# A hybrid decoder layer with expert retrieval: the first expert rows' copies, the last chunk's steps, the delta products, Gelu's table and the modulation rows are placed differently

## The chip, the cores and the metric

One core of one Trainium2 chip runs the whole layer. The metric is the device time of the kernel in microseconds, as the median of several runs. The engines are PE (matrix products), ACT (functions of one argument and copies out of PSUM), DVE (vector work), POOL (here it only issues copies) and SP (it only issues copies). The 16 DMA engines of the core carry the copies of all queues.

## The reference, cut to what matters

```
h    = rmsnorm(x) * (1 + sc1) + sh1
proj = h @ w_in              # feeds window attention, gated DeltaNet and two gates
o_d  = gated DeltaNet, 512 tokens as a chain of chunks, state S carried from one to the next
mrg  = sigmoid(g_a) * (o_att @ w_att_out) + sigmoid(g_b) * (o_d @ w_delta_out)
x    = x + gt1 * rmsnorm(mrg @ w_out)
h2   = rmsnorm(x) * (1 + sc2) + sh2
s    = (h2 @ w_query) . sub_keys           # 8 heads, 2 halves, 128 keys each
best 16 of 16 x 16 sums per head           # 16 experts of 16384 for each token and head
u, v = expert_u[idx], expert_v[idx]        # one row of 1024 of each, per token, head, expert
f    = sum(softmax(best) * gelu(h2 . u) * v)
x    = x + gt2 * rmsnorm(f)
```

The sizes are 512 prompt tokens and 8 sample tokens, 1024 channels, float32. `sh1 ... gt2` (the modulation) are six rows of 1024, the same for all prompt tokens.

## The kernel before

The 512 prompt tokens lie in four tiles of 128 tokens, the 8 sample tokens in a fifth. The first part, some 510 us, computes the modulation, the projections, attention, the DeltaNet and, for the first token tile alone, the merge, the output projection, `h2` and the first keys' search.

The second part is a loop over 260 ticks (`TICKS`). A unit is one head of one token tile, and a unit of prompt tokens has 8 ticks. Each tick handles two of the 520 gathers: a gather is an indirect copy, issued by POOL, of 128 expert rows of 2048 numbers (u and v side by side, 1 MB) into one of 7 ring slots (`SLOTS`). In gather n's order of use, DVE multiplies the u half with the tokens' `h2` (`dots_done`), ACT applies Gelu (line 809) and makes a diagonal matrix from it (line 813, `diag_ready`), and PE multiplies this with the v half (line 1454), which frees the slot (`ring_used`). POOL issues gather n as soon as slot n % 7 is free. So every engine has the same list of ticks, and between the steps of a tick each runs a piece of other work, the function `woven(i)`, at ticks that are written by hand in tables: the merge of the other token tiles, their output projection (`mix`), their two normalisations (`NORMAL`, `SECOND`), their queries, and the search of the keys for the unit after next (`search`, pieces 0 to 4).

PE and ACT hand results over by two PSUM banks in turn (`abank`, the class `Ring`): PE can fill a third only when ACT has emptied the first, and each engine takes its work strictly in program order. Some slots of the expert ring lie on memory of the first part: slot 3 on `Wc`, which the last chunk's `new_values(3)` reads, and slots 4 to 6 on the products `ATc` and the convolution results `ct`, which the last chunk's `carried(3)` and `query_products(3)` read. POOL's gathers 3 and later therefore wait for a semaphore of that chunk.

At the end of the first part stand, in the code before: the last chunk's `carried(3)`, `squares`, `root_o` (a square root on ACT), `normed` and `outputs(3)`, the queries 6 and 7 and the second block of scores. The delta products of the other token tiles (`other_deltas`, 8 of them) come at ticks 0 to 7, one each; the last chunk's `gated(3)`, which they need, at tick 0.

The modulation rows `gt1`, `sh2`, `sc2` and `gt2` are needed in all 128 partitions. SP copies them from DRAM with each row read 128 times: for the first token tile `v_first`, before the loop; for the others `v_later` (three copies, line 1528) and `v_g2` (one copy, line 1534), in the loop.

SP's queue also brings the weight blocks of 512 KB (line 1481), each when a place is free.

## Time and profile before

| | |
|---|---|
| median of 3 runs | 1899.26 us (1898.06 to 1901.24) |
| the profiled execution's own time | 1901.7 us |
| its span, first to last instruction | 1899.9 us |
| PE busy | 1445.7 us (76%) |
| DVE busy | 1249.1 us (66%) |
| ACT busy | 675.8 us (36%) |
| bytes moved by DMA | 645.41 MB, 555.82 MB of them on POOL's queue |
| mean granted TensorE clock | 0.829 |

The profiled execution lies 2.4 us above the median. A busy share is a mean over a first part that PE fills and a loop in which the copies run without a pause; it says little of either. The time of the profile's rows counts from the span's start.

### The profile page before, as it was taken

How to read it: one execution, taken by the hardware profiler on the slowest of the kernel's cores; microseconds unless marked ns; L12 is line 12 of the kernel's file. 1: busy time of each engine (PE TensorE's matmuls, PEld its weight loads, DVE VectorE, ACT ScalarE, POOL GpSimd, SP SyncE). 2: the span in 40 equal slices, each digit the busy share in tenths (PEclk: the TensorE clock that was granted, in tenths of full speed). 3: DMA queues.
4: the chain of work that ended last, by engine and by line, in shares of the span. 5: the costliest groups of instructions: out<-in, count | busy, mean ns of one | idle time of the engine just before them, and what ended most of it. 6: DMA issues, size and time to landing. Idle time of an engine off the chain costs nothing.

```text
span 1899.9 us, 22885 instructions
## 1 busy us (share of the span) xinstructions
PE 1445.7 (76%) x7702; PEld 673.0 (35%) x7702; DVE 1249.1 (66%) x2815; ACT 675.8 (36%) x1746; POOL 619.9 (33%) x590
## 2 busy tenths in 40 slices
PE   9999899999988879488777566755666665666665
PEld 4777678888734445133222111110110110000100
DVE  2077644776776656947767676676766777766765
ACT  3045444411344534634423332342322233322223
POOL 1100000000134434353445444445444444444442
PEclk9999999899999989699988776677666777776665
DMA  9533333213699999999999999999999999999997
GB/s 355 160 121 114 114 133 124 69 34 126 236 376 421 421 410 422 408 398 415 423 421 424 424 424 424 423 414 424 424 420 422 420 413 415 424 421 420 422 417 311
DMA packets 100453, 645.41 MB, mean 340 GB/s; under 512 B 11778, under 2 KB 11930, under 8 KB 32325
## 3 DMA queue, kind: packets, MB, share of 16 engines
q0 software_dynamic: 76912, 555.82, 70.8%
q1 hardware_dynamic: 23232, 88.04, 12.7%
q8 instruction: 61, 1.00, 0.2%
q14 instruction: 56, 0.46, 0.1%
q10 hardware_dynamic: 192, 0.09, 0.0%
HBM read 638.73 MB, written 6.18 MB: 339 GB/s over the span
## 4 chain that ended last, share of the span: by engine, by line
DMA 38%; PE 38%; DVE 8%; ACT 8%; issue 6%; POOL 1%; another core or an unknown queue 1%; ACTq 0%; DVEq 0%; SPq 0%; POOLq 0%
DMA arena<-in_euv,consts 38%; PE abank L840 21%; PE fsum L1454 4%; PE dbank L840 4%; PE dbank L1454 4%; DVE arena L2154 4%; ACT consts L813 2%; ACT arena L463 1%; ACT small L809 1%; POOL arena L446 1%; PE abank L1363 1%; ACT L720 1%; DMA arena<-in_wstream 1%; ACT L809 1%
## 5 line engine op out<-in xcount | busy, mean ns | idle before, releaser
L2154 DVE CUSTOM_DVE_ANT_0 arena<-arena 128x1024 f32<-128x1024 f32 x520 | 634.0, 1224 | 405.8 <-DMA arena<-in_euv,consts 402.2
L446 POOL DMA_INDIRECT arena<-in_euv,consts x520 | 586.9, 1129 | 766.9 <-PE fsum L1454 372.5
L840 PE MATMUL abank<-arena 128*128 128x256 f32 (+4 forms) x2400 | 529.6, 380 | 12.5 <-ACT arena L463 6.6
L1454 PE MATMUL dbank<-arena,consts 128*32 128x512 f32 x1024 | 355.2, 856 | 220.2 <-ACT consts L813 215.9
L840 PEld LDWEIGHTS abank<-arena 128*128 128x128 f32 (+1 forms) x2400 | 395.1, 190 | 163.2 <-issue 64.9
L1454 PE MATMUL fsum<-arena,consts 128*32 128x512 f32 x1024 | 295.1, 785 | 186.7 <-ACT consts L813 185.0
L809 ACT ACTIVATE small<-small 128x1 f32<-128x1 f32 x520 | 105.0, 202 | 697.4 <-DVE small L2154 684.0
L1454 PEld LDWEIGHTS dbank<-arena,consts 128*32 128x32 f32 x1024 | 41.7, 125 | 498.3 <-ACT consts L813 483.2
L463 ACT ACTIVATE arena<-abank 128x512 f32<-128x512 f32 (+5 forms) x228 | 111.4, 489 | 288.8 <-PE abank L840 268.3
L1454 PEld LDWEIGHTS fsum<-arena,consts 128*32 128x32 f32 x1024 | 37.5, 120 | 389.5 <-ACT consts L813 372.1
L813 ACT ACTIVATE consts<-arena,small 128x32 f32<-128x32 f32 x520 | 167.3, 322 | 17.2 <-ACT small L809 0.3
L840 PE MATMUL dbank<-arena 128*128 128x128 f32 (+5 forms) x552 | 85.4, 325 | 0.7 <-ACTq L636 0.7
L840 PEld LDWEIGHTS dbank<-arena 128*128 128x128 f32 (+1 forms) x552 | 72.2, 194 | 11.6 <-issue 5.6
L809 ACT ACT_TABLE_LOAD x50 | 64.2, 1283 | 3.7 <-DVE small L2154 2.0
L427 POOL DMA_DIRECT2D out_deltas<-arena x1 | 0.5, 539 | 169.7 <-DVEq L1789 169.7
L1683 DVE RECIPROCAL arena<-arena 128x520 f32<-128x520 f32 x8 | 27.2, 3403 | 37.6 <-ACTq L559 37.6
L463 ACT ACT_TABLE_LOAD x34 | 43.6, 1283 | 7.0 <-PE abank L840 4.9
L1654 DVE COPY arena<-arena 128x24 f32<-128x24 f32 x12 | 2.2, 180 | 64.7 <-ACTq L527 64.5
L2154 DVE DVE_READ_ACCUMULATOR2_ANT small<- 128x1 f32 x520 | 42.7, 82 | 0.0
L720 ACT ACT_TABLE_LOAD x32 | 41.1, 1283 | 1.3
L463 ACT ACTIVATE consts<-abank 128x32 f32<-128x32 f32 (+1 forms) x33 | 6.5, 197 | 96.1 <-PE abank L1363 67.3
L1376 PE MATMUL abank<-arena,consts 128*32 128x512 f32 x256 | 39.6, 669 | 1.1 <-ACT consts L463 0.8
(315 smaller groups left out, 1145.8 us busy)
## 6 DMA issues: line engine op xcount, KB each, us to landing
arena<-in_wstream SPq DMA_DIRECT2D x132, 512.0 KB, 4.5
arena<-in_euv,consts POOLq DMA_INDIRECT x520
arena<-in_wout SPq DMA_DIRECT2D x8, 1024.0 KB, 7.8
arena<-mod SPq DMA_DIRECT2D x7, 512.0 KB, 12.8
arena<-in_x SPq DMA_DIRECT2D x5, 512.0 KB, 6.8
arena<-in_sdel POOLq DMA_DIRECT2D x1, 2048.0 KB, 8.4
out_deltas<-arena POOLq DMA_DIRECT2D x1, 2048.0 KB, 11.9
out_yp<-arena SPq DMA_DIRECT2D x4, 512.0 KB
```

Of the source, the lines that this page charges most:

```text
L446: pool.indirect_dma_start(ring[n % SLOTS], None, I["euv"], bass.IndirectOffsetOnAxis(cur[:, u % 2, c:c + 1], 0)).then_inc(ring_in[n % SLOT ...
L463: step(A(dst, src, func, **kw), s.aring_free)
L720: A(gexp[r, :], best[r, :], ACT.Exp, bias=nbest[r, :], accum_out=gsum[r, :]).then_inc(s.gexp_ready, 1)
L809: step(A(gel[:, q % 2, place:place + 1], dot[:, q % 2, place:place + 1], ACT.Gelu), s.gelu_done)
L813: A(S[:, q % 2, place, :], E4g[:, u % 2, c0:c0 + 32], ACT.Copy, scale=gel[:, q % 2, place:place + 1]).then_inc(s.diag_ready, 1)
L840: return pe.matmul(out, lhsT, rhs, start=first, stop=last)
L1363: last = pe.matmul(b[32 * k:32 * k + 32, 8 * j:8 * j + 8], ident[:, 32 * j:32 * j + 32], pick[:, :, 4 * k:4 * k + 4], start=True, stop=Tru ...
L1376: last = pe.matmul(b[32 * k:32 * k + 32, :], ident[:, 32 * j:32 * j + 32], h2_all[t][:, g * 512:(g + 1) * 512], start=True, stop=True, ski ...
L1454: last = pe.matmul(out[e][to:to + 32, :], weighed, v, start=h == 0 and kk == 0, stop=h == PH - 1 and kk == 3, skip_group_check=True)
L1654: step(copy(us[:, :, 0:3], cst[:, m, :, :]))
L1683: step(recip(r, r))
L2154: TTR(uh, uh, rep[j] if t < NT else h2sb, 1.0, 0.0, ALU.mult, ALU.add, dot[:, n // NQ % 2, n % NQ:n % NQ + 1]).then_inc(s.dots_done, 1)
```

## The change

It makes these edits:

- POOL: gather 3 waits for the last chunk's new values instead of its squares; gathers 4 to 6, which waited for nothing more, wait until DVE has added that chunk's two `carried` products.
- DVE: `carried` and `squares` of the last chunk go from before the loop to tick 0, `normed` to tick 1, `gated` from tick 0 to tick 2.
- PE: the copies of `h2` for the first dots (`replicate`) go ahead of `carried(3)`; query 7 and the second scores go into tick 0, `outputs(3)` into tick 1, `replicate` 2 and 3 from ticks 0 and 1 to ticks 1 and 2. The 8 delta products go from ticks 0 to 7 to the ticks 2 to 7, two each at 6 and 7.
- ACT: a Gelu of one number stands ahead of the loop; the square root of the last chunk goes into tick 0.
- SP loads the 16 KB of modulation rows once, as 16 rows of 256 numbers, and no longer issues the three `v_later` copies and the `v_g2` copy. PE copies the rows into all partitions instead (`spread`: two products for 512 columns, with one column of the identity as the weights), ACT empties them; six at ticks 24 and 25, two at tick 48.

```diff
@@ POOL
                     if n == 3:
-                        pool.wait_ge(s.o_ready, NT)
+                        pool.wait_ge(s.vn_ready, NT)
+                    if n == 4:
+                        pool.wait_ge(s.S_ready, NT + 1)
@@ tables
-        OD_FROM, GATE_FROM, MIX_FROM = 0, 9, 26
+        GATE_FROM, MIX_FROM = 9, 26
+        OD_AT = {2: (0,), 3: (1,), 4: (2,), 5: (3,), 6: (4, 5), 7: (6, 7)}
+        SPREAD = {24: (0, 1, 2), 25: (3, 4, 5), 48: (6, 7)}
@@ ACT, ahead of the loop and in it
-            root_o(NT - 1)
-            first_query(6)
-            first_query(7)
-            scores(0, 1)
+            step(A(parts4[:, 4:5], parts4[:, 0:1], ACT.Gelu))
...
+                if i == 0:
+                    first_query(6)
+                    root_o(NT - 1)
                 woven(i - 1)
@@ ACT, woven
-                if i < 2:
-                    replicate(2 + i)
+                if i == 0:
+                    first_query(7)
+                    scores(0, 1)
+                if 1 <= i < 3:
+                    replicate(1 + i)
...
+                for c in SPREAD.get(i, ()):
+                    v = (v_later + [v_g2])[c // 2]
+                    empty(v[:, 512 * (c % 2):512 * (c % 2) + 512])
+                    act.sem_inc(s.later_ready, 1)
@@ PE
+            def spread(c):
+
+                b = aring.to_fill()
+                for q in range(2):
+                    row = 2 * c + q
+                    last = mm(b[:, 256 * q:256 * q + 256], consts[0:16, row:row + 1].to_broadcast([16, P]), mod_rows)
+                last.then_inc(s.aring_full, 1)
@@ PE, ahead of the loop
             new_values(3)
-            carried(3)
             replicate(0, 0)
             replicate(0, 1)
+            carried(3)
             first_query()
-            first_query()
-            scores(0, 1)
-            outputs(NT - 1)
@@ SP
+            sp.dma_start(mod_rows, bass.AP(tensor=I["mod"].tensor, offset=0, ap=[[256, 16], [1, 256]])).then_inc(s.mod_rows_in, 16)
...
-                if e == 0:
-                    for i, v in enumerate(v_later):
-                        sp.dma_start(v, bass.AP(tensor=I["mod"].tensor, offset=i * D, ap=[[0, P], [1, D]])).then_inc(s.mod_in_later, 16)
...
-            sp.wait_ge(s.h2_ready, 3)
-            sp.dma_start(v_g2, bass.AP(tensor=I["mod"].tensor, offset=3 * D, ap=[[0, P], [1, D]])).then_inc(s.g2_in, 16)
@@ DVE, ahead of the loop and in it
             decayed(3)
-            carried()
-            squares()
             gate_pattern(0)
-            normed(NT - 1)
...
                 if i == 0:
+                    carried()
+                    dve.sem_inc(s.S_ready, 1)
+                    squares()
+                if i == 1:
+                    normed(NT - 1)
+                if i == 2:
                     gated(NT - 1)
```

PE at the start of the loop, before. The first row is `new_values(3)`, the `dbank` x8 row `carried(3)`, L1376 `replicate`, the `skt` row the second scores, L1034 `outputs(3)`, L1454 the products of one tick's two gathers and 128x392 a delta product:

```order
L840 MATMUL abank<-arena 128x128 x4
L840 MATMUL dbank<-arena 128x128 x8
L1376 MATMUL abank<-arena,consts 32x512 x16
L840 MATMUL abank<-arena 128x128 x16
L840 MATMUL abank<-skt,arena 128x128 x4
L1034 MATMUL dbank<-consts,arena 128x128 x4
L1454 MATMUL fsum<-arena,consts 32x512 x4
L1376 MATMUL abank<-arena,consts 32x512 x8
L840 MATMUL abank<-arena 128x392 x4
L1454 MATMUL fsum<-arena,consts 32x512 x4
L1376 MATMUL abank<-arena,consts 32x512 x8
L840 MATMUL abank<-arena 128x392 x4
```

The same place in the change (L840 is L853 there, L1376 is L1397, L1034 is L1047, L1454 is L1481):

```order
L853 MATMUL abank<-arena 128x128 x4
L1397 MATMUL abank<-arena,consts 32x512 x16
L853 MATMUL dbank<-arena 128x128 x8
L853 MATMUL abank<-arena 128x128 x8
L1481 MATMUL fsum<-arena,consts 32x512 x4
L853 MATMUL abank<-arena 128x128 x8
L853 MATMUL abank<-skt,arena 128x128 x4
L1481 MATMUL fsum<-arena,consts 32x512 x4
L1047 MATMUL dbank<-consts,arena 128x128 x4
L1397 MATMUL abank<-arena,consts 32x512 x8
L1481 MATMUL fsum<-arena,consts 32x512 x4
L1397 MATMUL abank<-arena,consts 32x512 x8
```

The first gathers' products now stand ahead of a query, the scores and `outputs(3)`, and no delta product stands between the first three ticks' products.

DVE at the same place, before: `decayed` ends in the row with `delta<-delta,small`; `carried` and `squares` follow, the gate pattern (L2092), `normed` (L1962, L1963) and the first dot (L2154, two rows each):

```order
L1947 TENSOR_TENSOR delta<-delta,small 128x512
L1951 TENSOR_TENSOR delta<-delta,dbank 128x512
L1954 TENSOR_TENSOR arena<-arena,dbank 128x512
L1957 TENSOR_TENSOR arena<-arena 128x512
L1958 TENSOR_REDUCE small<-arena 128x4
L2092 TENSOR_TENSOR arena<-consts 128x512
L1962 RECIPROCAL small<-small 128x4
L1963 TENSOR_TENSOR arena<-arena,small 128x512
L2154 ISA arena,small<-arena 128x1024
```

And in the change (L1951 is L1974, L2154 is L2174, L2092 is L2115):

```order
L1970 TENSOR_TENSOR delta<-delta,small 128x512
L2115 TENSOR_TENSOR arena<-consts 128x512
L2174 ISA arena,small<-arena 128x1024
L2174 ISA small 128x1
L2174 ISA arena,small<-arena 128x1024
L2174 ISA small 128x1
L1974 TENSOR_TENSOR delta<-delta,dbank 128x512
L1977 TENSOR_TENSOR arena<-arena,dbank 128x512
L1980 TENSOR_TENSOR arena<-arena 128x512
L1981 TENSOR_REDUCE small<-arena 128x4
```

Dots 0 and 1 now stand ahead of the last chunk's four operations, and `normed`, which waits for ACT's square root, stands behind dots 2 and 3.

PE at ticks 24 and 25 in the change; the `onehot` rows are the six new `spread` products, and L1269 is the sample tokens' `mix` that opened tick 26 before, too:

```order
L1481 MATMUL fsum<-arena,consts 32x512 x4
L1384 MATMUL abank<-arena,consts 32x8 x16
L853 MATMUL abank<-onehot,consts 128x256 x6
L1481 MATMUL fsum<-arena,consts 32x512 x4
L853 MATMUL abank<-onehot,consts 128x256 x6
L1481 MATMUL fsum<-arena,consts 32x512 x4
L1269 MATMUL abank<-arena 8x64 x32
```

Before, these two ticks held no other work of PE than a unit's selection (L1384 here).

## Rows read from the trace of the kernel before

**Rows 1.** The page: DMA rate in 40 slices; DVE's dots, busy, idle before.

```profile
GB/s 355 160 121 114 114 133 124 69 34 126 236 376 421 421 410 422 408 398 415 423 421 424 424 424 424 423 414 424 424 420 422 420 413 415 424 421 420 422 417 311
...
L2154 DVE CUSTOM_DVE_ANT_0 arena<-arena 128x1024 f32<-128x1024 f32 x520 | 634.0, 1224 | 405.8 <-DMA arena<-in_euv,consts 402.2
```

**Rows 2.** Busy times by stretch; last: granted clock, DMA share, GB/s.

```profile
core 0: us, PE busy (x) PEld busy (x) DVE busy (x) ACT busy (x) POOL busy (x), PEclk, DMA share, GB/s
510.00:514.00 4.00, 3.18 (x34) 2.83 (x24) 2.61 (x4) 0.82 (x3) 2.65 (x4) 1.00 0.25 53
514.00:536.00 22.00, 19.23 (x133) 9.24 (x132) 17.92 (x51) 11.98 (x25) 8.67 (x8) 0.92 1.01 413
536.00:549.00 13.00, 10.61 (x71) 4.70 (x68) 9.72 (x31) 5.04 (x13) 4.26 (x4) 0.87 0.74 246
549.00:680.00 131.00, 110.56 (x587) 53.82 (x585) 87.08 (x214) 62.15 (x146) 57.10 (x49) 1.00 1.01 422
706.00:778.00 72.00, 55.26 (x492) 34.72 (x484) 47.78 (x106) 38.94 (x99) 28.90 (x25) 0.91 1.01 421
796.00:814.00 18.00, 10.79 (x53) 3.65 (x52) 16.26 (x29) 10.14 (x28) 9.39 (x8) 0.72 0.88 325
```

**Rows 3.** POOL's timeline: gathers 0, 4, 9 and 11 as issued.

```profile
510.94 1.35 POOL L446 DMA_INDIRECT arena<-in_euv,consts  x1 [0.28 <-POOL consts L435]
...
518.11 0.95 POOL L446 DMA_INDIRECT arena<-in_euv,consts  x1 [0.30 <-issue]
...
534.80 1.04 POOL L446 DMA_INDIRECT arena<-in_euv,consts  x1 [4.33 <-PE fsum L1454]
...
544.45 0.95 POOL L446 DMA_INDIRECT arena<-in_euv,consts  x1 [7.28 <-PE fsum L1454]
```

**Rows 4.** DVE's timeline at the start of the loop; L2154 are dots 0, 2, 4, 6.

```profile
513.29 0.69 DVE L1951 TENSOR_TENSOR delta<-delta,dbank 128x512 f32<-128x512 f32 x1 [1.19 <-PE dbank L840]
...
516.30 0.69 DVE L2092 TENSOR_TENSOR arena<-consts 128x512 f32<-128x512 f32 x1
520.11 0.18 DVE L1962 RECIPROCAL small<-small 128x4 f32<-128x4 f32 x1 [3.12 <-ACT small L640]
...
521.05 1.22 DVE L2154 CUSTOM_DVE_ANT_0 arena<-arena 128x1024 f32<-128x1024 f32 x1
...
526.95 1.20 DVE L2154 CUSTOM_DVE_ANT_0 arena<-arena 128x1024 f32<-128x1024 f32 x1
...
532.65 1.22 DVE L2154 CUSTOM_DVE_ANT_0 arena<-arena 128x1024 f32<-128x1024 f32 x1
...
537.54 1.22 DVE L2154 CUSTOM_DVE_ANT_0 arena<-arena 128x1024 f32<-128x1024 f32 x1
```

**Rows 5.** ACT's timeline: the table load, first Gelu and first diagonal of the loop.

```profile
523.95 1.28 ACT L809 ACT_TABLE_LOAD   x1 [0.16 <-ACT arena L463]
525.24 0.20 ACT L809 ACTIVATE small<-small 128x1 f32<-128x1 f32 x1
525.48 0.32 ACT L813 ACTIVATE consts<-arena,small 128x32 f32<-128x32 f32 x1
```

**Rows 6.** PE's timeline: ticks 0 and 2 (L1454), delta products (128x392).

```profile
525.85 2.37 PE L1454 MATMUL fsum<-arena,consts 128*32 128x512 f32 x8 [2.26 <-ACT consts L813]
...
538.63 4.42 PE L840 MATMUL abank<-arena 128*128 128x392 f32 x8 [2.39 <-ACT arena L463]
542.98 1.18 PE L1454 MATMUL fsum<-arena,consts 128*32 128x512 f32 x8
544.10 2.90 PE L840 MATMUL abank<-arena 128*128 128x392 f32 x8
```

**Rows 7.** SP's timeline and the DMA issues: modulation rows in the loop.

```profile
706.05 1.38 SPq L1528 DMA_DIRECT2D arena<-mod  x3
...
768.90 0.33 SPq L1534 DMA_DIRECT2D arena<-mod  x1
```

**Rows 8.** DVE's timeline: the last waits for gathers around the normalisations.

```profile
770.87 1.23 DVE L2154 CUSTOM_DVE_ANT_0 arena<-arena 128x1024 f32<-128x1024 f32 x1 [0.72 <-DMA arena<-in_euv,consts]
...
777.93 1.23 DVE L2154 CUSTOM_DVE_ANT_0 arena<-arena 128x1024 f32<-128x1024 f32 x1 [0.48 <-DMA arena<-in_euv,consts]
...
814.91 1.23 DVE L2154 CUSTOM_DVE_ANT_0 arena<-arena 128x1024 f32<-128x1024 f32 x1 [2.33 <-DMA arena<-in_euv,consts]
```

More of the change, by code:

```diff
@@ L185, in build @@
         v_g2 = at(Z0, D)
+        mod_rows = onehot[0:16, 0:256]
         xq, gq, fq, sq = at(HT0 + 3136, 256), at(HT0 + 3392, 256), at(GB0 + 2 * D, 256), at(GB0 + 2 * D + 256, 256)
@@ L247, in build @@
             ex_ready  mg_ready E_ready L_ready lm_ready a2_ready wt_ready S_ready r_ready vn_ready qs_ready
-            o_ready orms_ready on_ready od_done sg_ready sa_ready sp_ready sn_ready vd_ready sd_ready ods_done xs_ready merged0_ready merged_ready rows_in brow_in mrow_ready mrows_ready mod_out mod_in mod_in_later smod_in ada_ready gate_ready
-            g2_in sg2_in mx_ready mr_ready fs_ready fr_ready h2_ready h2T_ready qry_ready  sc_ready scs_ready best_ready gexp_ready eg_ready
+            o_ready orms_ready on_ready od_done sg_ready sa_ready sp_ready sn_ready vd_ready sd_ready ods_done xs_ready merged0_ready merged_ready rows_in brow_in mrow_ready mrows_ready mod_out mod_in later_ready smod_in ada_ready gate_ready
+            mod_rows_in sg2_in mx_ready mr_ready fs_ready fr_ready h2_ready h2T_ready qry_ready  sc_ready scs_ready best_ready gexp_ready eg_ready
             egs_ready cur_ready E4g_ready rep_ready h2sb_ready dots_done gelu_done diag_ready f_out y_ready
@@ L740, in woven @@
                 u, t, h, k = TICKS[i]
-                if i < 2:
-                    replicate(2 + i)
+                if i == 0:
[3 more added lines that the diff above has]
+                    replicate(1 + i)
                 if scores_at(i):
                     scores(*scores_at(i))
-                if OD_FROM <= i < OD_FROM + KT:
-                    empty(gbL[:, i - OD_FROM, :], slice(0, TOK - P))
+                for c in OD_AT.get(i, ()):
+                    empty(gbL[:, c, :], slice(0, TOK - P))
                 if i in GATE_AT:
@@ L1382, in woven @@
                 u, t, h, k = TICKS[i]
-                if i < 2:
-                    replicate(0, 2 + i)
-                if OD_FROM <= i < OD_FROM + KT:
-                    if i == OD_FROM:
+                if i == 0:
+                    first_query()
+                    scores(0, 1)
+                if i == 1:
+                    outputs(NT - 1)
+                if 1 <= i < 3:
+                    replicate(0, 1 + i)
+                for c in OD_AT.get(i, ()):
+                    if c == 0:
                         pe.wait_ge(s.od_done, NT)
                         pe.wait_ge(s.ods_done, 1)
-                    other_deltas(i - OD_FROM)
+                    other_deltas(c)
                 if scores_at(i):
@@ L1395, in woven @@
                     first_query()
+                for c in SPREAD.get(i, ()):
+                    if c == 0:
+                        pe.wait_ge(s.mod_rows_in, 16)
+                    spread(c)
                 for e, n in mixes_at(i):
@@ L2104, in finish @@
             def finish(t):
-                dve.wait_ge(s.g2_in, 16)
+                dve.wait_ge(s.later_ready, 8)
                 dve.wait_ge(s.fr_ready, t + 1)
@@ L2128, in woven @@
                         dve.wait_ge(s.smod_in, 48)
-                        dve.wait_ge(s.mod_in_later, 48)
+                        dve.wait_ge(s.later_ready, 6)
                     normal_part(LATER[NORMAL[i]], mean_at("n", NORMAL[i]))
@@ L2157, in _ @@
                 if i == 0:
+                    carried()
+                    dve.sem_inc(s.S_ready, 1)
+                    squares()
+                if i == 1:
+                    normed(NT - 1)
+                if i == 2:
                     gated(NT - 1)
```

## The prediction, made before the change was run

> **What bounds the kernel now.** I read the page first, for the DMA rate over the whole span, then the busy times by stretch, to find where the rate drops, then the timelines of POOL, DVE, ACT and PE around each drop, to see who was late. The 40 slices show two kernels in one: up to the eleventh slice the rate is anything between 34 and 376 GB/s, from there to the last slice it stands at 398 to 424 [rows 1]. In the loop DVE's dots have 405.8 us of idle time in front of them, and 402.2 of it end with a gather that lands [rows 1]. So the loop is bound by bytes: a gather is 128 x 2048 x 4 = 1.049 MB, 2.5 us at 421 GB/s, and 520 of them make 1295 us. A change can gain there only in three ways: the stream starts earlier, it has fewer holes, or it carries fewer bytes.
>
> The stretches show two holes [rows 2]. From 536 to 549 the rate is 246 GB/s instead of 421, which is (421 - 246) / 421 x 13 = 5.4 us of stream lost. From 796 to 814 it is 325, which is 4.1 us lost; there DVE is busy 16.26 of 18 us, and between 777.93 and 814.91 no dot waits for a gather [rows 8]: DVE, with the normalisations of four tiles, is the bound of that stretch.
>
> The first hole comes from slots, not from POOL's early waits. Gathers 9 and 11 are issued at 534.80 and 544.45, and both had waited 4.3 and 7.3 us for a product of PE (L1454) that frees a slot [rows 3]. The product of tick 0 begins only at 525.85 [rows 6], though gather 0 was issued at 510.94 [rows 3], because the first dot waits until 521.05 behind the last chunk's `normed`, which itself waits 3.12 us for ACT's square root [rows 4], and Gelu's table is then loaded, 1.28 us, behind that dot [rows 5]. The product of tick 2 begins at 542.98, behind a delta product of 4.42 us that had stood behind ACT's copies [rows 6].
>
> **The change, part by part.** *Stream start.* Gather 0 is issued no earlier: nothing ahead of the selection moves. By 514 some 4 x 53 = 0.2 MB have come [rows 2], so bytes flow from 513.5, 2.6 us after the issue; gather k is in at about 516.0 + 2.5k. Gather 3's earlier release is worth 0: gathers 0 to 2 keep the stream busy until 521, and it was issued long before that.
>
> *Tick 0.* Dot 0 can run at 516.1 and dot 1 when gather 1 is in, 518.5 to 519.7. `carried` and `squares` take 3.0 us (513.29 to 516.30 [rows 4]) and follow: 522.7. Their first half sets the new semaphore for gather 4 at 521.4, against an issue at 518.11 [rows 3]; bytes 2.6 us later are at 524.0, the four gathers ahead end at 523.5: **a new hole of 0.5 us**. With Gelu's table in place (loaded behind the `replicate` copies, about 516 to 517.3, while DVE waits for gather 0) the two products of tick 0 are done at about 518.6 and 521 instead of 527.
>
> *Ticks 1 to 3.* A pair of dots takes 2.3 us. Between the pairs' starts 526.95, 532.65 and 537.54 [rows 4] lie then 3.4 us (search pieces 2 and 3) and 2.6 us (piece 4); pieces 0 and 1 take 2.4 of the 3.6 us before 526.95, `gated` 0.8 of the rest. With these DVE's dots 2, 4 and 6 start at 525.1, 531.7 (behind `normed`, 0.9) and 537.4 (behind `gated`): DVE gains almost nothing, it was full. PE and ACT gain. Products 2 and 3: dot 2 ends at 526.3, the table comes back to Gelu in 1.3 (the square root took it away, a load more than before), two Gelus and diagonals 1.0 [rows 5], query 7 and the scores 0.9, the products 1.1: slots 2 and 3 are free at 530 to 531, gather 9 goes out some 4 us earlier. Products 4 and 5: dot 4 ends at 532.9, the table returns from the softmax's exponential at 534.2, products end at 536.5, against 544 before [rows 6]. Gather 11 goes out at about 536.5 instead of 544.45; the eleven gathers ahead of it last until 516.0 + 25 + 0.5 = 541.5. **The hole of 5.4 us closes.**
>
> *The delta products*, now behind tick 2. The first needs a bank that ACT empties only after Gelu 7, at 541.0; it takes 2.90 to 4.42 us [rows 6], so product 6 ends at 544.4 to 545.9, gather 13's bytes begin at 547.0 to 548.5, and what is ahead lasts until 547.7 (with one weight block). A hole of 0 to 0.8, taken as 0.4. Two products at ticks 6 and 7 are 5.8 us against 5.0 of gathers per tick, covered by a full ring. Start of the loop: 5.4 - 0.5 - 0.4 = **4.5 us**, bounds 2.0 (PE later by another delta product, 2.5) and 5.4.
>
> *Modulation rows.* Three copies of 128 x 4 KB (0.524 MB, 1.25 us each) leave a full stream at 706 [rows 7]: **3.7 us**. That is the upper end. To use it the engines must run 3.7 us further ahead; PE is idle 16.7 and DVE 24.2 of the 72 us to 778 [rows 2], so there is room, but not evenly; the lower end is 2.0. I take 3.7. The fourth copy, at 768.90 [rows 7], stands just ahead of the stretch that DVE bounds; DVE's dots wait for gathers only 0.72 + 0.48 = 1.2 us in it [rows 8]; bounds 0.5 and 1.2, **0.8** taken.
>
> *What replaces them.* A `spread` of 512 columns is two products of 256 columns: four of 392 take 2.90 [rows 6], so two take 0.95, and ACT's copy 0.6. Six at ticks 24 and 25, where the third and fifth wait for a bank until ACT is past a Gelu, put off products by some 1.5 us; the ring holds more than 10 us of gathers there, so 0. If that cover were gone it would be 3 us. Two at tick 48 come just after the second hole, when the ring is refilling: 0 to 0.95, taken as 0.3. The 16 KB load and SP's issue are before 470 and free.
>
> Sum: 4.5 + 3.7 + 0.8 - 0.3 = 8.7 us. Against the profiled execution's 1901.7 that gives 1893.0; it lies 2.4 above the median of 1899.26, so I forecast a median of **1890.6**. The second hole stays, since DVE's work in it is not touched.
>
> *Two rules weighed.* A table load is 1.28 us here [rows 5]. The Trainium skill (ScalarE: Activation LUTs, Table sets: the hidden batching unit) counts some 2.7 us for each change of table set and so speaks against one more change. By that figure, as an estimate, products 4 and 5 would come 2.8 us later, gather 11's bytes at 541.9 instead of 539.1, 0.4 us after the queue has run dry, and the sum would be 8.3 instead of 8.7; the row has the shorter time, and I go by it. The skill (DMA: Bandwidth & Descriptors, Specifications) gives an HBM limit of about 358 GB/s per core; by it, as an estimate, the four copies would be worth 5.9 us instead of 5.0, and the sum some 9.5. The stretches show 421 to 422 GB/s [rows 2], so the rows decide.
>
> **The rivals.**
> - *Everything pays.* No new hole, PE at 2.4 GHz throughout: 5.4 + 3.7 + 1.2 = 10.3 us, 1889.0. For it: the ring's cover is wide; against it: gather 4's new wait. The part of this case that I count apart gains over 10.5.
> - *Only the bytes pay.* The hole at 536 moves to gathers 13 to 23, as PE does the same delta products in fewer ticks: 3.7 + 0.8 - 0.3 = 4.2 us, 1895.1. For it: PE is busy 110.56 of 131 us after 549 [rows 2].
> - *The change doesn't do what it says.* The earlier first copies lie in a queue that is full anyway (as gather 3 does), the hole moves, and the bytes saved at 706 only fill a ring that DVE then drains no faster from 778 on. I leave 1 us: 1898.3. Against it: DVE has 24 us of idle in between.
> - *Slower.* PE's clock. Delta products took 4.42 us at a granted clock that was down (0.87 in the mean of 536 to 549) and 2.90 at full clock [rows 2, 6]. If the clock is at 1.2 GHz from 541 on, ticks 2 to 5 take PE 6.8 us and ticks 6 and 7 11.2 each against 5.0 of gathers: 4 x 1.8 + 2 x 6.2 = 19.6 late, less some 11 of ring cover, 8.6 of hole. That alone is no loss (4.2 + 5.4 - 8.6 = 1.0 gained); it decides when the low clock lasts past tick 16, where each pair of ticks (a query and a gate) adds some 1.2 more; up to tick 23 it is 9.8 more, and the time 1908. Against it: from 549 to 680 the clock was 1.00 [rows 2].
>
> **How the numbers follow.** A run of this kernel can be told from no change beyond about 0.2%, 3.8 us. Chances: the forecast (6 to 10.5 us gained) 0.53, more than that 0.13, only the bytes (3.8 to 6) 0.14, no change 0.13, slower 0.07. So faster 0.80, same 0.13, slower 0.07. The range must leave out 0.2: gains above 12 (0.05) and below 2.3 (0.15) lie outside 1887 to 1897; the forecast's own range is 1888.8 to 1893.3.
>
> **What would show it.** Dot 0 near 516 and dot 2 near 525; products of tick 2 near 536; gather 4 issued near 521.5 and gather 11 near 536.5; the rate above 400 GB/s from 514 on with no dip but two small ones near 523 and 547; no copies from the modulation rows in the loop; a dip like that of 796 to 814, some 8 us earlier. I am wrong if the dip at 536 comes back after 547, if PE's clock is low from 541 to 590, or if the second dip has grown by what the stream gained before it.

## The result, and the profile after

| | before | change |
|---|---|---|
| median | 1900.27 us (1897.07 to 1901.88, 13 runs) | 1895.31 us (1891.82 to 1898.08, 13 runs) |
| ratio to before | | 0.9979, 95% interval [0.9971, 0.9986] |
| span of the profiled execution | 1899.9 us | 1894.1 us |
| bytes moved by DMA | 645.41 MB | 643.33 MB |

The change is faster by 4.0 us by the ratio (2.7 to 5.5); the two medians lie 5.0 apart. The ratio, which has an interval, is what is used below. The forecast was 8.7 us. A second timing beside other runs of the kernel before gave 0.9977 [0.9967, 0.9987]. Of the runs below, one of the 12 with the rows alone and two of the 12 with the rows added were in a slower state at a lower granted clock, and the ratios leave them out.

The page answers to [rows 1] first: the rate in 40 slices, then DVE's dots, now on line L2174, with their busy time and the idle time in front of them.

```profile
GB/s 355 161 115 120 115 134 125 69 34 125 236 375 422 421 410 422 388 418 422 421 420 420 424 425 423 424 423 424 421 418 423 415 417 413 423 420 420 425 413 308
...
L2174 DVE CUSTOM_DVE_ANT_0 arena<-arena 128x1024 f32<-128x1024 f32 x520 | 634.0, 1224 | 408.5 <-DMA arena<-in_euv,consts 401.1
```

As before, the loop runs at what the copies give, and the dots wait 401 us for gathers that land. So the gain must lie in one of the three ways that the prediction names. The busy times by stretch of the change, with the columns of [rows 2], tell which:

```profile
510.00:514.00 4.00, 4.00 (x36) 1.09 (x29) 1.39 (x2) 2.72 (x5) 3.09 (x4) 1.00 0.61 184
514.00:536.00 22.00, 15.32 (x86) 9.37 (x88) 17.23 (x50) 10.90 (x24) 8.26 (x8) 0.77 0.94 370
536.00:549.00 13.00, 10.47 (x84) 4.70 (x77) 11.59 (x35) 4.96 (x16) 4.36 (x5) 0.87 0.93 364
549.00:680.00 131.00, 119.32 (x609) 60.64 (x607) 85.81 (x212) 63.64 (x148) 52.84 (x46) 0.94 1.01 417
706.00:778.00 72.00, 56.53 (x436) 34.24 (x435) 52.93 (x117) 41.58 (x104) 32.24 (x25) 0.85 1.01 422
790.00:808.00 18.00, 11.15 (x51) 3.84 (x50) 16.13 (x29) 9.69 (x27) 9.13 (x8) 0.59 0.87 323
```

The hole of 536 to 549 is smaller (364 GB/s against 246), but 514 to 536, which ran at 413, now runs at 370. DVE's stretch stays as it was, 6 us earlier (323 GB/s in 18 us, DVE busy 16.13). Cut into shorter stretches, the same view of the change reads:

```profile
522.00:526.00 4.00, 3.75 (x18) 2.81 (x16) 3.90 (x19) 0.89 (x2) 3.17 (x3) 0.65 0.63 199
526.00:536.00 10.00, 6.30 (x32) 3.14 (x36) 9.58 (x26) 6.41 (x14) 4.29 (x5) 0.66 1.02 423
536.00:541.00 5.00, 3.33 (x32) 0.94 (x24) 4.82 (x13) 2.37 (x9) 3.35 (x3) 1.00 0.96 334
541.00:548.00 7.00, 6.13 (x49) 3.19 (x50) 5.77 (x22) 1.82 (x4) 0.32 (x1) 0.76 1.00 421
548.00:556.00 8.00, 8.00 (x34) 3.38 (x33) 6.55 (x17) 4.01 (x15) 4.88 (x6) 1.00 0.85 301
```

Three of them are holes. Each loses (421 - rate) / 421 of its length: 2.1 us at 522, 1.0 at 536 and 2.3 at 548, together 5.4 us. That is as much as the one hole of the kernel before lost, so three smaller holes have taken its place. POOL's timeline says who held the gathers; these are gathers 0, 1, 4, 9, 11 and 13 (the bracket is the idle time before, and who ended it):

```profile
509.56 1.34 POOL L452 DMA_INDIRECT arena<-in_euv,consts  x1 [0.28 <-POOL consts L439]
511.20 1.09 POOL L452 DMA_INDIRECT arena<-in_euv,consts  x1 [0.30 <-issue]
...
522.22 1.33 POOL L452 DMA_INDIRECT arena<-in_euv,consts  x1 [7.43 <-DVEq L2179]
...
533.90 1.77 POOL L452 DMA_INDIRECT arena<-in_euv,consts  x1 [4.79 <-PE fsum L1481]
...
537.84 0.94 POOL L452 DMA_INDIRECT arena<-in_euv,consts  x1 [0.66 <-PE fsum L1481]
...
547.68 0.94 POOL L452 DMA_INDIRECT arena<-in_euv,consts  x1 [7.37 <-PE fsum L1481]
```

**Gather 4** waited 7.43 us for L2179, the new semaphore. DVE's timeline shows why it was late:

```profile
515.47 1.23 DVE L2174 CUSTOM_DVE_ANT_0 arena<-arena 128x1024 f32<-128x1024 f32 x1 [4.03 <-DMA arena<-in_euv,consts]
...
519.22 1.23 DVE L2174 CUSTOM_DVE_ANT_0 arena<-arena 128x1024 f32<-128x1024 f32 x1 [2.52 <-DMA arena<-in_euv,consts]
...
520.37 0.68 DVE L1974 TENSOR_TENSOR delta<-delta,dbank 128x512 f32<-128x512 f32 x1
```

Dot 1 starts 3.75 us behind dot 0, when gather 1 lands, not 2.5, and the two `carried` additions (L1974, L1977) stand behind it. DVE idles 4.03 us ahead of dot 0 and 2.52 ahead of dot 1. PE's `carried(3)`, which the additions need, is done at 515.53 here, since the `replicate` copies stand ahead of it. So DVE could have added in the second of these gaps as things stand, and in the first if PE's products had come first as well.

**Gathers 9 to 13** waited for PE. PE's timeline shows the second scores (`skt`), the products of tick 1 (L1481), those of tick 2, the first delta product (128x392), and the products of tick 3. Behind it stands ACT's: the last diagonal of tick 1 and the copy of query 7:

```profile
529.70 2.07 PE L853 MATMUL abank<-skt,arena 128*128 128x128 f32 x8 [3.95 <-ACTq L709]
531.70 1.94 PE L1481 MATMUL fsum<-arena,consts 128*32 128x512 f32 x8
...
536.53 1.09 PE L1481 MATMUL fsum<-arena,consts 128*32 128x512 f32 x8
...
541.87 4.55 PE L853 MATMUL abank<-arena 128*128 128x392 f32 x8 [2.53 <-ACT arena L469]
546.34 1.06 PE L1481 MATMUL fsum<-arena,consts 128*32 128x512 f32 x8
```

```profile
529.11 0.32 ACT L823 ACTIVATE consts<-arena,small 128x32 f32<-128x32 f32 x1
529.34 0.26 ACT L469 ACTIVATE arena<-abank 128x128 f32<-128x128 f32 x1
```

The scores waited 3.95 us for ACT's copy of query 7, which stands behind the Gelus of tick 1; so PE came to the products of that tick only at 531.70, though ACT's diagonals had been ready since 529.43. And the first delta product took 4.55 us in front of the two products that free the slots of gathers 13 and 14.

How far each dot moved is read against gather 0, since the whole first part comes earlier or later from one execution to the next (below). The table has the start of dot n less the issue of gather 0, from the timelines of DVE and POOL, less the same of before, in us (a minus is earlier). The lower rows are the kernels of the experiments:

| kernel | dot 48 | dot 70 | dot 128 | dot 519 | ratio [95%] |
|---|---|---|---|---|---|
| change | +1.0 | -4.3 | -4.6 | -4.4 | 0.9979 [0.9971, 0.9986] |
| the change again | +0.9 | -3.8 | -4.0 | -3.7 | 0.9977 [0.9967, 0.9987] |
| rows alone | 0.0 | -5.6 | -4.6 | -3.5 | 0.9986 [0.9974, 0.9998] |
| start alone | +0.1 | -0.7 | -0.2 | +0.8 | 1.0008 [0.9999, 1.0017] |
| carried ahead | -2.6 | -7.4 | -7.7 | -7.7 | 0.9965 [0.9953, 0.9977] |
| deltas one tick later | -1.2 | -5.9 | -5.5 | -5.9 | 0.9966 [0.9953, 0.9979] |
| both, and query 7 | -4.5 | -8.8 | -9.3 | -8.9 | 0.9957 [0.9942, 0.9971] |
| the same again | -4.6 | -8.3 | -8.7 | -8.3 | 0.9945 [0.9928, 0.9961] |
| the same, rows by SP | -4.9 | -5.6 | -5.9 | -6.1 | 0.9973 [0.9963, 0.9984] |
| root ahead | -4.9 | -9.3 | -9.5 | -8.4 | 0.9960 [0.9945, 0.9974] |

Up to dot 48 the change has gained nothing; from there to dot 70, past 706 us, where the three copies were, it gains 5.3 us. Their bytes are 3.7 us of that; dot 70 does not wait for its gather, so its place also tells how far the ring was ahead. Dot 128 does wait, and all four copies lie before it: there the change and the kernel with the rows alone are both 4.6 us nearer, against 5.0 by the bytes.

### The profile page after: what moved, and what is told of

Read it like the earlier page. It is cut to its first block, busy times and chain, and to the rows that moved or that the text cites. A ratio compares the mean times of both kernels' runs of the same rounds, so it can differ in the third digit from the quotient of the medians.

```text
span 1894.1 us, 22966 instructions
## 1 busy us (share of the span) xinstructions
PE 1458.0 (77%) x7734; PEld 684.2 (36%) x7734; DVE 1248.9 (66%) x2815; ACT 682.1 (36%) x1756; POOL 623.1 (33%) x590
## 2 busy tenths in 40 slices
DMA packets 99909, 643.33 MB, mean 340 GB/s; under 512 B 11730, under 2 KB 11898, under 8 KB 31781
## 4 chain that ended last, share of the span: by engine, by line
DMA 40%; PE 37%; DVE 9%; ACT 6%; issue 6%; POOL 2%; DVEq 0%; SPq 0%; ACTq 0%; POOLq 0%
DMA arena<-in_euv,consts 40%; PE abank L853 21%; DVE arena L2174 4%; PE fsum L1481 4%; PE dbank L853 4%; PE dbank L1481 3%; POOL arena L452 2%; ACT consts L823 1%; ACT small L819 1%; ACT arena L469 1%; ACT L726 1%; PE fsum L893 1%; PE dbank L893 1%; DVE arena L1884 0%; DMA arena<-in_wstream 0%
## 5 line engine op out<-in xcount | busy, mean ns | idle before, releaser
L2174 DVE CUSTOM_DVE_ANT_0 arena<-arena 128x1024 f32<-128x1024 f32 x520 | 634.0, 1224 | 408.5 <-DMA arena<-in_euv,consts 401.1
L853 PE MATMUL abank<-arena 128*128 128x256 f32 (+4 forms) x2400 | 533.4, 382 | 11.8 <-ACT arena L469 6.0
L1481 PE MATMUL dbank<-arena,consts 128*32 128x512 f32 x1024 | 355.8, 846 | 216.6 <-ACT consts L823 216.1
L853 PEld LDWEIGHTS abank<-arena 128*128 128x128 f32 (+1 forms) x2400 | 397.8, 192 | 161.7 <-issue 71.3
L1481 PE MATMUL fsum<-arena,consts 128*32 128x512 f32 x1024 | 292.9, 774 | 171.0 <-ACT consts L823 170.1
L1481 PEld LDWEIGHTS dbank<-arena,consts 128*32 128x32 f32 x1024 | 41.6, 125 | 496.7 <-ACT consts L823 488.2
L469 ACT ACTIVATE arena<-abank 128x512 f32<-128x512 f32 (+6 forms) x236 | 115.9, 491 | 290.4 <-PE abank L853 272.4
L1481 PEld LDWEIGHTS fsum<-arena,consts 128*32 128x32 f32 x1024 | 36.8, 120 | 373.4 <-ACT consts L823 353.6
L853 PE MATMUL dbank<-arena 128*128 128x128 f32 (+5 forms) x552 | 85.3, 325 | 0.0
L853 PEld LDWEIGHTS dbank<-arena 128*128 128x128 f32 (+1 forms) x552 | 72.2, 194 | 11.4 <-issue 6.5
L819 ACT ACT_TABLE_LOAD x50 | 64.2, 1283 | 6.8 <-DVE small L2174 5.3
L469 ACT ACT_TABLE_LOAD x34 | 43.6, 1283 | 14.6 <-PE abank L853 12.7
L2174 DVE DVE_READ_ACCUMULATOR2_ANT small<- 128x1 f32 x520 | 43.0, 83 | 0.0
L726 ACT ACT_TABLE_LOAD x32 | 41.1, 1283 | 1.4
L1397 PE MATMUL abank<-arena,consts 128*32 128x512 f32 x256 | 35.3, 624 | 0.0
```

What stands on the lines that cost most here:

```text
L469: step(A(dst, src, func, **kw), s.aring_free)
L726: A(gexp[r, :], best[r, :], ACT.Exp, bias=nbest[r, :], accum_out=gsum[r, :]).then_inc(s.gexp_ready, 1)
L819: step(A(gel[:, q % 2, place:place + 1], dot[:, q % 2, place:place + 1], ACT.Gelu), s.gelu_done)
L853: return pe.matmul(out, lhsT, rhs, start=first, stop=last)
L1397: last = pe.matmul(b[32 * k:32 * k + 32, :], ident[:, 32 * j:32 * j + 32], h2_all[t][:, g * 512:(g + 1) * 512], start=True, stop=True, ski ...
L1481: last = pe.matmul(out[e][to:to + 32, :], weighed, v, start=h == 0 and kk == 0, stop=h == PH - 1 and kk == 3, skip_group_check=True)
```

## The experiments

Theory A, made from the trace above: the rows of modulation pay some 5 us, the start of the loop pays nothing, because three new holes take what the old one gave. Rivals: B, the start does pay and the bytes are lost in a full ring; C, the gain is half the bytes' and for the rest the first part's, whose gather 0 went out 1.4 us earlier.

**Rows alone.** The kernel before with `mod_rows`, `spread` and its waits, and without SP's four copies:

```diff
+        SPREAD = {24: (0, 1, 2), 25: (3, 4, 5), 48: (6, 7)}
...
+            sp.dma_start(mod_rows, ...).then_inc(s.mod_rows_in, 16)
...
-                    for i, v in enumerate(v_later):
-                        sp.dma_start(v, ...).then_inc(s.mod_in_later, 16)
...
-            sp.dma_start(v_g2, ...).then_inc(s.g2_in, 16)
```

> The kernel before, with the modulation rows alone changed: SP no longer issues the four copies of 128 x 4 KB, PE makes six pieces at ticks 24 and 25 and two at tick 48. Theory A (the bytes are all that the change pays, the start of the loop gives nothing): 2.08 MB less at 421 GB/s, some 5 us below the kernel before, ratio 0.9972 to 0.9978, as much as the whole change; the stream is as before until 700 us, with the hole of 536 to 549. Theory B (the start pays its 4.5 us in time too, and the bytes are mostly lost to a ring that is full anyway): 0 to 2 us below, ratio 0.999 to 1.000. Theory C (neither; the change's 5 us come from the first part, whose last steps came 1.4 us earlier, and half of the bytes): 2 to 3 us, ratio 0.9985.

Measured 1896.55 us, 0.9986 [0.9974, 0.9998]: 2.7 us, 0.4 to 4.9. The middle is C's number; A's 5 us lie at the interval's edge and B's 0 to 2 inside it, so the measured time decides little here. The stream shows -4.6 at dot 128 and -3.5 at the end, which speaks for A.

**Start alone.** The changed kernel with the lines of that diff the other way round: SP's copies are back, `SPREAD` is gone.

> The changed kernel with SP's four copies of modulation rows back and PE's pieces gone, so that only the start of the loop is changed. Theory A: the hole of 536 to 549 is closed, but two new ones, ahead of gathers 4 and 13, take it back, so by gather 48 the stream is within 0.5 us of before and the time is that of the kernel before, -1 to +1 us, ratio 0.9995 to 1.0005. Theory B: 3 to 4.5 us below, ratio 0.9976 to 0.9984. Theory C: gather 0 goes out 1.4 us earlier than before here too, and 1 to 1.5 us are left at the end, ratio 0.9993.

Measured 1899.35 us, 1.0008 [0.9999, 1.0017]. B falls: the start alone is worth nothing, or costs up to 3 us. C falls too. Its time would be 0.9993, and gather 0 went out at 507.6 us here, at 507.7 in the kernel with the rows alone, whose first part is that of before but for one load of 16 KB, against 510.94 before. That spread belongs to an execution.

**Carried ahead.** One of the suspected waits is taken away, by doing early what gather 4 waits for:

```diff
@@ PE, ahead of the loop
+            carried(3)
             replicate(0, 0)
             replicate(0, 1)
-            carried(3)
@@ DVE, ahead of the loop
+            carried()
+            dve.sem_inc(s.S_ready, 1)
+            squares()
             gate_pattern(0)
```

(and the same three lines out of DVE's tick 0).

> The changed kernel with the last chunk's two carried products again ahead of the copies of h2 on PE, and their additions and the squares again ahead of the first dot on DVE, where it waited 4.0 us for gather 0. Theory A, the hole at 522 to 526 comes from gather 4's wait for these additions alone: gather 4 is issued before 519, the hole of about 2 us is gone, and dots from the second tick on come about 2 us earlier; as later holes lie behind PE, 1 to 2 us of it are left at the end: 6 to 7 us below the kernel before, ratio 0.9964 to 0.9971. Rival (the first four gathers are late because the queue fills slowly, or the products of tick 0 are later by the swap and give the gain back at gathers 7 to 13): the hole goes on to 526 to 549, and the time is that of the change, ratio 0.9979.

Measured 1892.57 us, 0.9965 [0.9953, 0.9977]: 6.6 us below before. Gather 4 goes out at 515.37, and the hole at 522 is gone; so is the one at 536, where PE now reaches the products of tick 1 at 527.51 instead of 531.70, at a higher granted clock. The one ahead of gather 13 stays: 305 GB/s from 541 to 548 is 1.9 us lost. The intervals of this time and of the change's still touch; that the edit pays rests on the trace as well, where the last dot is 3.3 us nearer to gather 0 than in the change. POOL's timeline (gathers 4 and 13) and the stretches of this kernel:

```profile
515.37 1.14 POOL L452 DMA_INDIRECT arena<-in_euv,consts  x1 [0.30 <-issue]
...
544.43 0.95 POOL L452 DMA_INDIRECT arena<-in_euv,consts  x1 [8.96 <-PE fsum L1481]
```

```profile
522.00:526.00 4.00, 1.98 (x17) 1.79 (x16) 3.80 (x11) 2.79 (x7) 0.94 (x1) 1.00 1.02 430
526.00:536.00 10.00, 7.88 (x60) 2.92 (x60) 9.46 (x26) 5.98 (x13) 4.21 (x4) 1.00 1.01 423
536.00:541.00 5.00, 2.19 (x4) 1.27 (x5) 5.00 (x17) 2.13 (x6) 0.00 (x0) 0.74 1.02 429
541.00:548.00 7.00, 7.00 (x62) 3.21 (x60) 5.87 (x19) 2.28 (x8) 2.12 (x2) 0.94 0.83 305
```

**Deltas one tick later.**

```diff
-        OD_AT = {2: (0,), 3: (1,), 4: (2,), 5: (3,), 6: (4, 5), 7: (6, 7)}
+        OD_AT = {3: (0,), 4: (1,), 5: (2,), 6: (3, 4), 7: (5, 6), 8: (7,)}
```

> The changed kernel with the delta products one tick later each (ticks 3 to 8 in place of 2 to 7; two at ticks 6 and 7, one at 8). Theory A, the hole at 548 to 552 comes from the first delta product, 4.55 us on PE ahead of the products of gathers 6 and 7 that free slots for 13 and 14: gather 13 goes out 3 to 4.5 us earlier, that hole of about 2 us is gone, and 1.5 to 2 us are left at the end: 6.5 to 7 us below the kernel before, ratio 0.9963 to 0.9969. Rival (PE has too much work from 530 to 600 whatever its order, so the hole moves by one tick, to gather 15, or to gathers 17 to 23): the time is that of the change, ratio 0.9979.

Measured 1893.15 us, 0.9966 [0.9953, 0.9979]: 6.5 us below before. Gather 13 goes out at 542.15, 5.5 us earlier than in the change (6.4 against gather 0, which went out at 510.48 here), and the stretch from 548 is full; the hole of gather 4 is there as in the change. The rival, that PE's work only pushes the hole along, would show a dip behind 549. POOL (gather 13) and the stretches:

```profile
542.15 0.94 POOL L452 DMA_INDIRECT arena<-in_euv,consts  x1 [1.17 <-PE fsum L1481]
```

```profile
522.00:526.00 4.00, 4.00 (x18) 2.88 (x15) 3.79 (x16) 1.57 (x2) 2.49 (x3) 0.57 0.71 227
...
548.00:556.00 8.00, 7.89 (x31) 2.81 (x29) 7.35 (x21) 2.81 (x9) 5.62 (x6) 1.00 1.01 423
```

**Both, and query 7.** Both repairs, and on ACT the copy of query 7 ahead of the Gelus of tick 1:

```diff
                 if i == 0:
                     first_query(6)
                     root_o(NT - 1)
+                    first_query(7)
...
                 if i == 0:
-                    first_query(7)
                     scores(0, 1)
```

> The changed kernel with both repairs, the carried additions ahead of the first dot and the delta products one tick later, and with ACT's copy of query 7 ahead of the Gelus of tick 1, so that the second scores no longer wait on PE ahead of the products of that tick. Theory A (three separate holes, ahead of gathers 4, 9 to 12 and 13, of 2.1, 1.0 and 2.3 us, each with its own cause): the rate stays above 400 GB/s from 514 to 560, dots from the eighth tick on lie about 5 us nearer to gather 0 than in the change, and the time is 8 to 10 us below the kernel before, ratio 0.9947 to 0.9958. Rival (one resource, PE or DVE, is full from 515 to 570 and every hole closed opens a later one): no more than the better of the two repairs alone, ratio 0.9963 to 0.9968.

> The kernel with both repairs and the earlier query a second time, beside the two others: 8 to 9 us below the kernel before, ratio 0.9942 to 0.9971 as in its first timing, and, by theory A, 4 to 5 us below the one with SP's copies; by the rival 6 to 8 us below it.

Measured 1890.79 us, 0.9957 [0.9942, 0.9971], and again 1889.91 us, 0.9945 [0.9928, 0.9961]: 8 to 10 us below before; only the kernel of the root ahead (below) is as fast. Both intervals end at or below 0.9971, where the change's begins. No hole is left between 522 and 556:

```profile
522.00:526.00 4.00, 2.90 (x24) 2.52 (x22) 3.80 (x10) 2.51 (x7) 0.94 (x1) 1.00 1.01 426
526.00:536.00 10.00, 7.76 (x52) 2.08 (x52) 9.46 (x26) 6.07 (x14) 4.29 (x4) 1.00 1.01 424
536.00:541.00 5.00, 4.04 (x41) 1.80 (x42) 5.00 (x17) 2.52 (x8) 1.76 (x2) 0.71 1.01 428
541.00:548.00 7.00, 7.00 (x32) 3.04 (x30) 5.79 (x20) 2.69 (x10) 3.34 (x4) 0.97 1.01 424
548.00:556.00 8.00, 8.00 (x35) 3.79 (x28) 6.08 (x17) 5.13 (x12) 4.30 (x4) 1.00 1.01 416
```

**The same, rows by SP.** This kernel with SP's four copies back, by the lines of the start alone.

> The kernel with both repairs and the earlier query, but with SP's four copies of modulation rows back and PE's pieces gone. Theory A: the start of the loop, with its three holes closed, pays the 4.5 us that the forecast gave it, and the rows the rest: 4 to 5 us below the kernel before, ratio 0.9973 to 0.9979, and 4 to 5 us above the kernel with both repairs. Rival (the repairs pay only where the rows are gone as well, since a start that is earlier reaches DVE's stretch at 796 to 814 with a full ring and waits there): within 2 us of the kernel before, ratio 0.9990 to 1.0000.

Measured 1894.29 us, 0.9973 [0.9963, 0.9984]: 5.1 us below before (3.0 to 7.0), with dot 48 nearer by 4.9. So a start without holes is worth what the prediction gave it (4.5, at most 5.4), and it pays by itself. Beside the second timing of the kernel without SP's copies, the rows are worth 0.9973 - 0.9945 = 0.0028, some 5.3 us; by these intervals, give or take some 4 us.

**Root ahead.** The square root in front of the load of Gelu's table. Two table loads were to fall away; in the trace one does, four being left of five between 514 and 536:

```diff
@@ ACT, ahead of the loop
             replicate(1)
+            root_o(NT - 1)
             step(A(parts4[:, 4:5], parts4[:, 0:1], ACT.Gelu))
@@ ACT, tick 0
                     first_query(6)
-                    root_o(NT - 1)
                     first_query(7)
```

> As the kernel with both repairs and the earlier query, with the last chunk's square root also ahead of the loop, in front of the load of Gelu's table, so that two of the five table loads of ACT between 514 and 536 are gone, at the price of tick 0's first Gelu 1.6 us later. Theory A: no hole is left there for it to close, since the ring covers more than 1.3 us, so the time is that of the kernel with both repairs within 1 us, ratio 0.9947 to 0.9960. Rival (ACT's table loads are what still holds PE's products): 1 to 2.5 us faster still, ratio 0.9935 to 0.9945.

Measured 1890.95 us, 0.9960 [0.9945, 0.9974], as without it. The rival's 0.9935 to 0.9945 ends where the interval begins: where the stream has no hole, one load less on ACT brings nothing that this timing can tell.

**Rows three times**, to measure the price of a byte. The kernel before, the three copies of line 1528 made three times, with SP waiting for each set:

```diff
-                    for i, v in enumerate(v_later):
+                    for i, v in list(enumerate(v_later)) * 3:
+                        if i == 0:
+                            if again:
+                                sp.wait_ge(s.mod_in_later, 48 * again)
+                            again += 1
```

> The kernel before, with the three copies of modulation rows in the stream at 706 us made three times over instead of once: 3.15 MB more, which at 421 GB/s are 7.5 us. Theory A (a byte in the full stream costs its time, to the end): 6.5 to 8 us above the kernel before, ratio 1.0034 to 1.0042. Theory B (the ring and the idle time of DVE between 706 and 778 take up most of it, as the copies' removal brought only 2.7 us by the clock): 1 to 4 us above, ratio 1.0005 to 1.0021.

Measured 1918.29 us, 1.0108 [1.0091, 1.0125], 20.5 us: neither theory. The edit did more than add bytes. SP's waits held its queue for 39 us, and the next quarter of the output projection's weights, issued at 725.21 before, went out at 741.28. PE stood still 18.77 us ahead of 761.16, and the stream fell to 151 GB/s. SP's timeline, PE's, a stretch, and POOL's gather 0:

```profile
702.20 39.03 SPq L1533 DMA_DIRECT2D arena<-mod  x9
741.28 0.43 SPq L1487 DMA_DIRECT2D arena<-in_wout  x1
```

```profile
761.16 1.89 PE L1256 MATMUL abank<-arena 128*8 128x64 f32 x64 [18.77 <-issue]
```

```profile
760.00:774.00 14.00, 12.84 (x114) 9.25 (x115) 6.76 (x10) 8.91 (x19) 3.07 (x3) 0.80 0.41 151
```

```profile
507.82 1.33 POOL L446 DMA_INDIRECT arena<-in_euv,consts  x1 [0.28 <-POOL consts L435]
```

The last row is one more witness against C: a first part that is that of the kernel before, and gather 0 at 507.82.

**Rows added**, the same bytes where SP has nothing waiting behind them:

```diff
-                if e == 0:
+                if e == 1:
+                    sp.wait_ge(s.mod_in_later, 48)
+                if e < 2:
                     for i, v in enumerate(v_later):
...
                 load(n)
+                m = n - N_AGAIN - 4
+                if m in (0, 3, 6):
+                    sp.wait_ge(s.g2_in, 16 + 16 * (m // 3))
+                    sp.dma_start(v_g2, ...).then_inc(s.g2_in, 16)
```

> The kernel before with 3.15 MB more of the same copies of modulation rows, this time where SP has nothing waiting behind them: the three again at 725 us, and the fourth three more times between the loads of query weights after 827 us. Theory A (a byte in the full stream costs its time, to the end): 7.5 us at 421 GB/s, ratio 1.0035 to 1.0043, with no hole behind 741 as in the run with the copies three times over. Theory B (the engines behind the ring hold the stream up anyway, and hide half of it or more): 0 to 4 us, ratio 1.0000 to 1.0021.

Measured 1907.97 us, 1.0040 [1.0028, 1.0052]: 7.6 us for 3.15 MB, 5.3 to 9.9, against 7.5 by the stream's rate. Theory A holds and B's 0 to 4 us fall; of this kernel the time alone is read. At that price the 2.08 MB are 5.0 us.

**The change again**, beside the last repair:

> The changed kernel itself, beside the same runs of the kernel before as the three others: 4 us below, ratio 0.9971 to 0.9986 as in its first timing. Its gather 0 goes out anywhere from 507.5 to 511 us if the first part's differences are those of one execution against another, and at 509.5 to 509.7 again if they belong to the kernel.

Measured 1894.48 us, 0.9977 [0.9967, 0.9987]. Gather 0 went out at 509.6 again, which speaks neither way by itself; the other kernels' 507.6 to 510.9, and 509.4 and 508.0 in two executions of one and the same kernel, decide.

## Why the prediction failed at the start of the loop

**The step that failed is the term "Start of the loop: 5.4 - 0.5 - 0.4 = 4.5 us", which measured 0.** The old hole did go, but "a new hole of 0.5 us" ahead of gather 4 was 2.1, the one ahead of gather 13, "taken as 0.4", was 2.3, and "The hole of 5.4 us closes" left 1.0 between 536 and 541. Even the lower bound of 2.0 was too high, because it priced one delay and three holes came.

- *Gather 1's landing.* The times in this list are counted from the issue of gather 0 (510.94 in the forecast's rows, 509.56 here), unless they are said to be a trace's own. The forecast had gather 1 in at 7.6 to 8.8 us and went on with the early end; dot 1, which waits for it, came at 9.7. DVE's work behind it took what was costed (additions and squares 3.1 us against 3.0, the search pieces 2.4). So dots 2, 4 and 6 came at 16.3, 22.9 and 28.7 instead of 14.2, 20.8 and 26.5: the same 2 us each.
- *Gather 4.* The mechanism was named and only its size was off. The new semaphore let it go at 12.7 instead of 10.5. The bytes of the four gathers ahead ran out near the forecast's 12.6 (in the trace's own time 295 GB/s from 522 to 523, then 41 and 147), and the new ones came some 2 us later. The prediction let DVE's additions stand behind a landing without asking what DVE does ahead of it: 4.03 us of idle. Carried ahead, the hole goes, and the ratio falls from 0.9979 to 0.9965, some 2.6 us.
- *Gathers 9 and 11.* The slots of tick 1 were to be free at 19.1 to 20.1; gather 9 went out at 24.3. Two us of that are DVE's. The rest is query 7 and the scores, costed at 0.9 in all, which stood in PE's queue behind ACT: 3.95 us of wait, then 2.07.
- *Gather 13.* The first delta product was to start at 30.1 and take 2.90 to 4.42; it started at 32.3, DVE's 2 us late, and took 4.55. Gather 13 went out at 38.1, where the forecast's latest was 35.0. And the forecast's cover ahead of it held one weight block, 1.25 us, that did not come: SP issued none between 505.01 and 552.42 of the trace's own time. The kernel with the additions carried ahead shows what that is worth. Its gather 13 went out at 34.9, inside the forecast's bounds, and its hole was still 1.9 us, as the bytes ahead ran out at some 35.3 (544.8 of its own trace) instead of 36.8.
- *Modulation rows.* 3.7 + 0.8 - 0.3 = 4.2 us forecast. Measured: 2.7 alone, 5.3 on the repaired kernel, 5.5 between the change and the start alone (1.0008 - 0.9979), 5.0 by the added bytes. The term holds within what these intervals tell. A `spread` took 0.98 us at full clock (1.96 for two, from 673.00), as forecast, and 1.44 in the mean of eight (11.5 us):

```profile
L853 PE MATMUL abank<-onehot,consts 16*128 16x256 f32 x32 | 11.5, 517 | 1.9 <-ACT arena L469 1.9
...
673.00 1.96 PE L853 MATMUL abank<-onehot,consts 16*128 16x256 f32 x8 [0.72 <-ACT arena L469]
```

- *DVE's stretch* at 796 kept its hole, as forecast, and came 6 us earlier (4.6 against gather 0), not 8, as the start had given nothing.
- *The rivals.* "Only the bytes pay" (1895.1) has the time that came, and a hole at gather 13 with it; the stated 1887 to 1897 holds the measured time because this case was counted in. But its reason, PE's delta products in fewer ticks, is not what the runs show: one tick later and packed as densely they leave no hole there. The holes ahead of gathers 4 and 9 to 12 it did not have; the first of these the forecast itself had seen and priced too low. So that its time came so close is in part luck. "Slower" by PE's clock did not come: the stretch from 549 to 680 was granted 0.94, not half.

The rule on table loads that was weighed can be seen in one place more. ACT's copy before the softmax ends at 532.40, the load follows, and the exponential starts at 533.80, 1.40 us later in all:

```profile
531.80 0.60 ACT L469 ACTIVATE arena<-abank 128x512 f32<-128x512 f32 x1 [2.21 <-PE abank L853]
532.50 1.28 ACT L726 ACT_TABLE_LOAD   x1
533.80 0.31 ACT L726 ACTIVATE arena<-arena 128x16 f32<-128x16 f32 x1
```

The Trainium skill (ScalarE: Activation LUTs, What ACT_TABLE_LOAD costs) gives 1283 ns for the load, which these rows bear out, and 1380 ns more for a drain; here they show 0.1 us between the copy's end and the load's start.

What stays open: Gelu's table loaded early was not tried by itself, nor the copy of query 7 without the two repairs, so what the scores' wait alone costs is read from the trace and not tested.

## What to carry to other kernels

A hole in a stream is the difference of two times, and it never comes out below zero: if both are known to 1 us, a hole forecast at 0.5 is 0 at best and 2.5 at worst, so sum such terms by what their later end costs, not by their middle. And a delay that stands early in a chain is not one term: the 2 us by which gather 1 landed late came back in front of gathers 4, 9 and 13. When a wait is moved onto an engine, look for that engine's idle time ahead of the place, here 4 us in front of a landing, and put the work that others wait for there. In a queue that runs in order, a short step that waits for another engine is priced by what stands behind it: the scores' 2 us and the delta product's 4.5 each held two gathers.

## What the runs showed of the hardware

- Dot 1, which waits for gather 1, starts 3.75 us behind dot 0 in the change, where the queue was all but empty before these gathers (33 GB/s from 508 to 510), though in the full stream 1.049 MB take 2.5. In the four traces whose DVE waits for both gathers it is 3.4 to 3.8 us. The rate of 514 to 522 was 390 GB/s, so bytes of later gathers came in between; how the first copies share the engines was not tested.
- PE's granted clock between 526 and 536 was 0.66 in the mean in the change, so for a part of it the lower of its two levels, 1.2 GHz, behind waits of 2.62 and 3.95 us. With the additions ahead it was 1.00, behind waits of 0.68 and 2.44. The same scores took 2.07 us in the one and 1.16 in the other, so here the longer waits cost more than their own length.
- The seven copies of modulation rows, 512 KB each, land 12.8 us after their issue in the kernel before, and the weight blocks of the same size after 4.5 (medians of its DMA issues). Much of the difference is that copies are issued together: one by itself landed after 6.1 us ahead of the loop and after 8.2 in it, the three of line 1528 after 13.8 to 20.3. Their price in time is by bytes all the same: 7.6 us (5.3 to 9.9) for 3.15 MB, where the rate gives 7.5.
- Gather 0 goes out anywhere from 507.6 to 510.9 us in the traces of the kernel before, the change and ten of its variants. A trace that begins a stage 1 to 3 us earlier says nothing of a change until a second execution has been read.
